# Parts of a modulation section placed between the output projection's groups, and zero matmuls in norm 2

## What was changed

In layer 0 parts 0, 1 and 2 of the filler section are made behind groups 1, 2 and 3 of the output projection; before, part 0 stood behind group 3, part 1 behind the norm's sums and part 2 behind the router. In layer 1 part 0 is made behind group 1 and part 1 behind group 3; before, they stood behind group 3 and behind the norm's sums. Nine matmuls of zeros (`warm`), which layer 1 had behind its router, are now made in layer 0 as well, where part 2 was. Part 3 of layer 0 stays where it was.

```diff
                 fill = last_section(l)
+                last = section_slots(*fill) - 1
                 for i in range(4):
                     w = landed(("out", l, i // 2)).rearrange("p (k n) -> p k n", k=KD)
                     bank = begin((("mix", i), l))
...
                         section_columns(l, 2)
                     else:
                         raw_logits(l, i - 1)
-                section_rows(*fill, 0)
+                        if i <= last:
+                            section_rows(*fill, i - 1)
+                if last == 1:
+                    section_rows(*fill, 1)
                 pe.wait_ge(part_ready, l + 1)
                 norm_sums(("ssq2", l), sq2, 2 * l + 1, (0,), True, False)
                 raw_logits(l, 3)
                 norm_sums(("ssq2", l), sq2, 2 * l + 1, (6, 7), False, True)
-                section_rows(*fill, 1)
-
                 bank = begin(("router", l))
...
-                if l + 1 < DEPTH:
-                    section_rows(*fill, 2)
-                else:
-                    warm((("tok", 3), l), 9)
+                warm((("tok", 3), l), 9)
                 token_rows(0)
```

## What the kernel has to compute

```python
for l in range(DEPTH):                                  # DEPTH = 2
    sh1, sc1, gt1, sh2, sc2, gt2 = _modulation(c, w_mod[l], b_mod[l])   # silu(c) @ w_mod + b_mod
    h = _rmsnorm(x, g_mix[l]) * (1 + sc1) + sh1
    ...                                                 # projection, attention, mLSTM scans
    x = x + gt1 * _mixer_out(att, h_ml, og, g_mh[l], w_out[l])          # output projection
    h = _rmsnorm(x, g_ffn[l]) * (1 + sc2) + sh2         # norm 2
    x = x + gt2 * _moe(h, w_router, b_router, w_e_gate[l], w_e_up[l], w_e_down[l])  # 16 experts
```

## Where the time went without the edit

| what | value |
|---|---|
| time, median of 3 runs (lowest to highest) | 820.68 us (819.59 to 820.82) |
| profiled execution: its own time | 823.76 us |
| profiled execution: span | 822.0 us |
| PE busy | 774.2 us (94%) |
| mean DMA rate over the span | 352 GB/s |
| chain that ended last: PE / DMA / DVE | 83% / 8% / 5% |
| idle of PE before the gate and up matmuls of the experts (L1047, ring blocks), all of both layers | 8.5 us |

### One profiled run, no edit

The page is one execution under the profiler, slowest core; times in us unless marked ns, Lnnn a source line. Parts: engine busy times, 40 slices in busy tenths (PEclk is TensorE's granted clock), DMA queues, the critical chain, the costliest instruction groups (busy, mean ns, idle before and its releaser), DMA issues.

```text
span 822.0 us, 10865 instructions
## 1 busy us (share of the span) xinstructions
PE 774.2 (94%) x4663; PEld 408.6 (50%) x4663; DVE 267.8 (33%) x513; ACT 188.5 (23%) x382; POOL 54.0 (7%) x65
## 2 busy tenths in 40 slices
PE   3799999999999999998889999999999999999986
PEld 2265556785534443444343746688653444344423
DVE  0203165614422233212232303871442323212223
ACT  3221135504311110110032212370431211011101
POOL 0040060100100000000000003300010000000000
PEclk9799999999999999999999999999999999999999
DMA  8998449996999999999999955329569999999991
GB/s 352 387 358 328 181 173 406 382 429 260 419 430 427 427 428 425 430 425 430 424 411 390 371 190 198 117 95 428 220 242 428 430 427 427 428 424 430 425 420 63
DMA packets 41090, 289.42 MB, mean 352 GB/s; under 512 B 3336, under 2 KB 5696, under 8 KB 23632
## 3 DMA queue, kind: packets, MB, share of 16 engines
q1 hardware_dynamic: 39312, 285.30, 84.8%
q0 software_dynamic: 1488, 3.31, 1.2%
q10 hardware_dynamic: 240, 0.08, 0.0%
HBM read 286.31 MB, written 2.37 MB: 351 GB/s over the span
## 4 chain that ended last, share of the span: by engine, by line
PE 83%; DMA 8%; DVE 5%; ACT 2%; issue 2%; SPq 1%; DVEq 0%; ACTq 0%
PE ps L1047 25%; PE ps L711 16%; PE ps L1069 13%; PE ps L965 7%; DMA ring<-in_w_e_down 5%; PE ps L1033 4%; PE ps L723 3%; PE ps L605 3%; DMA ring<-in_w_mod 3%; PE ps L1080 2%; DVE xT L1521 1%; PE ps L1056 1%; PE ps L841 1%; PE ps L866 1%; PE ps L667 1%
## 5 line engine op out<-in xcount | busy, mean ns | idle before, releaser
L1047 PE MATMUL ps<-ring,xe 128*64 128x512 f32 x720 | 208.4, 604 | 8.5 <-issue 8.4
L711 PE MATMUL ps<-ring,hT 128*128 128x512 f32 (+1 forms) x320 | 129.8, 567 | 2.7 <-ACT hT L1234 2.7
L1047 PEld LDWEIGHTS ps<-ring,xe 128*64 128x64 f32 x720 | 66.7, 139 | 126.0 <-issue 126.0
L1069 PE MATMUL ps<-ring,ex 128*32 128x512 f32 x736 | 99.0, 593 | 1.8 <-ACT ex L1425 0.9
L711 PEld LDWEIGHTS ps<-ring,hT 128*128 128x128 f32 x320 | 62.6, 197 | 67.4 <-issue 61.6
L1047 PE MATMUL ps<-beside,xe 128*64 128x512 f32 x208 | 71.9, 603 | 2.8 <-issue 2.7
L1847 DVE COPY ye<-ps 64x512 f32<-64x512 f32 x16 | 10.9, 683 | 155.8 <-PE ps L1069 155.8
L1069 PEld LDWEIGHTS ps<-ring,ex 128*32 128x32 f32 x736 | 28.8, 110 | 57.2 <-issue 56.1
L965 PE MATMUL ps<-hT,ring 128*128 128x256 f32 x256 | 57.1, 381 | 0.0
L1831 DVE RECIPROCAL ex<-ex 128x512 f32<-128x512 f32 x16 | 53.6, 3352 | 0.5
L965 PEld LDWEIGHTS ps<-hT,ring 128*128 128x128 f32 x256 | 48.0, 190 | 7.2 <-issue 0.8
(11 more groups left out here) (269 smaller groups left out, 764.9 us busy)
## 6 DMA issues: line engine op xcount, KB each, us to landing
ring<-in_w_mod SPq DMA_DIRECT2D x24, 2048.0 KB, 12.5
ring<-in_w_e_up SPq DMA_DIRECT2D x23, 2048.0 KB, 20.3
ring<-in_w_e_down SPq DMA_DIRECT2D x23, 2048.0 KB, 23.1
ring<-in_w_e_gate SPq DMA_DIRECT2D x22, 2048.0 KB, 21.7
ring<-in_w_in SPq DMA_DIRECT2D x10, 2048.0 KB, 23.3
beside<-in_w_e_gate SPq DMA_DIRECT2D x8, 2048.0 KB, 21.4
beside<-in_w_e_down SPq DMA_DIRECT2D x7, 2048.0 KB, 18.8
beside<-in_w_e_up SPq DMA_DIRECT2D x5, 2048.0 KB, 20.5
```

What stands on the lines that cost most here:

```text
L711: mm = pe.matmul(bank[:, 0:width], hT[:, k, b * P:(b + 1) * P], w[:, k, :], start=(k == 0), stop=(k == KD - 1))
L1047: mm = pe.matmul(bank[64 * j:64 * j + 64, :], xe[:, k, c:c + PLACES], w[j][:, k, :], start=(k == 0), stop=(k == KD - 1))
L1069: mm = pe.matmul(bank[32 * g:32 * g + 32, :], hidT[:, k, c:c + SLOTS], w[j][:, k, half * 512:(half + 1) * 512], start=(k == 0), stop=(k == ...
```

## Forecast, written ahead of the run

The end of group 3 was taken to bound both norm 2's chain and the weight stream, without slack to absorb delay. Delays of 3.84 and 1.93 us summed to 5.8 us on 820.7 us: forecast 826.5 us, range 824.5 to 829.0.

## Measured

Slower: a run takes 0.86% more time than it did.

The kernel became slower: 828.6 us median of 12 runs (824.6 to 833.2) against 820.6 us (12 runs, 819.0 to 827.6). The ratio is 1.0086 with a 95% interval of 1.0065 to 1.0108, that is 7.1 us (5.3 to 8.9). The profiled execution took 826.7 us, with a span of 824.8 us.

The account below looks back on a forecast made before the run.

Parts of the forecast that it names:

- the sum of 5.8 us: Delay ahead of group 3's end: 3.84 us for two parts in layer 0 plus 1.93 us for one in layer 1.
- the prediction's core: End of output projection's group 3 releases norm 2's serial chain and the stalled DMA stream; ending later moves both, 5.8 us.
- What the change removes behind group 3: Behind group 3: slot still holds a part, norm-sums part filled a wait, part 2 swapped for similar-length zeros; saves nothing.
- Early release of the parts' slots: DMA queue: slots freed earlier don't help, since it issues in order and stands at the block waiting for group 3.
- The rival: Experts: 8.5 us idle hides the delay if the stream catches up; about 821 us; chance within 0.2% 0.06.
- The gap and the clock: Before the router: some 2.3 us unfilled may lower the granted clock and stretch token rows, up to about 1.5 us a layer.

## Afterwards

### Why the prediction was right, and what it mis-sized

It forecast 826.5 us (824.5 to 829.0) from 820.7 us; 828.6 us was measured, 7.1 us (5.3 to 8.9) above before by the ratio. The mechanism was right. That the sum of 5.8 us came as near as it did is partly luck: it held 0.6 us too much for the delay, and nothing for a rest of some 2 us that was named only as a risk.

**Main cause: the last group of the output projection ends later, and both norm 2 and the weight stream hang on it.** This was the prediction's core, and the runs bear it out. With nothing but zero matmuls put ahead of groups 2 and 3 in layer 0 and of group 2 in layer 1, and every part left in its old place, the kernel was 5.9 us (4.4 to 7.4) slower, most of the change's 7.1 us (5.3 to 8.9). The profiles place the loss: from the first group to the experts layer 0 went from 48.55 to 52.05 us and layer 1 from 48.20 to 49.93 us. No run delays the stream alone. One execution of the changed kernel shows that the chain alone moves the stream as well: a fall of the clock ahead of the experts made the chain 1.55 us longer, the stream's rate fell to 229 GB/s from 223 to 227 us (389 GB/s in another execution of the same kernel), and the last gate and up block of layer 0 was used 212.8 us behind the stream's restart, where the other seven profiles have 211.2 to 212.2 us.

**The size of the delay was off by a tenth.** The sum took 1.92 us for each of the three parts that now stand ahead of group 3, the length of a part's row in the timeline, and came to 5.8 us. Set between two groups a part lengthens the chain by 1.72 us, less than its row, which overlaps those of its neighbours; the two layers together gave 5.2 us.

**What the change removes behind group 3 saved nothing**, as forecast: in the profiles the experts started by the whole delay later, to within 0.2 us, but for the one execution just told. The taken part (1.92 us) had run while TensorE waited for the root: the wait grew from 0.44 to 2.29 us.

**Early release of the parts' slots didn't help**, as forecast. The queue stood at the block that waits for group 3, with 0 GB/s ahead of it, and then issued four blocks at once in layer 0 where two had gone before. In all eight profiles the first matmuls on the last gate and up block of layer 0 stand 211.2 to 212.8 us behind the restart of the stream, the longest being the execution told above, whether that came at 189 or at 196 us. The stream runs at the same rate before and after (427 GB/s each from 212 to 404 us) and carries the delay to their end.

**The rival, that the experts' waits for DMA hide the delay, is refuted** by the times: 4.7 to 7.2 us of loss (no interval reaches below 3.1 us) in every kernel that delays group 3, with the parts or with zeros, where it allowed 1 us. The equal ends of layer 0 in the first two profiles (423.11 and 423.15 us) looked like it. They came from falls of the clock that the profiled execution of before had ahead of that point and the other hadn't: one in the projections (22.52 us for what took 20.84 us after) and one in the last expert pair (32 matmuls in 8.78 us, 7.09 us after) make up 3.4 us, and the delay in layer 0 was 3.5 us.

**The gap and the clock: the risk was real, its price isn't settled.** The prediction named the unfilled stretch ahead of the router and up to 1.5 us a layer. TensorE did idle 2.29 us there, and the granted clock fell to its lower level (1.2 of 2.4 GHz) behind it in all five such gaps of three profiles: eight of the zero matmuls behind them took 2.7 to 3.6 us. It fell in none of the nine places in which the stretch was filled (nine took 2.1 us). In two of the three profiles of layer 0 (one of the changed kernel and the one with the change in layer 0 alone) the clock was 0.76 on average from 200 to 207 us, and the fall cost the path at most 0.2 us, as it used up 0.77 us that TensorE had to spare ahead of the experts; in the third, of the changed kernel again, the clock was 0.51 over the same stretch, and that cost 1.55 us. By the times, taking the filling away alone gave +3.0 us (1.0 to 5.0), with zeros put back +1.5 us (0 to 3.0); the whole change gave +7.1 and +7.2 us, with zeros in the gap +4.7 us (3.1 to 6.2). These pairs put the gap at 1.5 and 2.4 us, and zeros ahead of the groups, the same delay without a gap, at 1.2 us (7.1 less 5.9). About 2 us would close the sum (5.2 + 2 = 7.2 us), but each pair of intervals overlaps, so this price is likely, not shown. The clocks of the single runs say more than their times: a mean granted clock of 0.985 or less stands beside 15 of the 38 runs of kernels that leave the stretch empty, and beside 5 of the 82 runs of the others, the kernel before among them. The empty stretch lowers the clock, then, but not in every execution, and the fastest runs of the changed kernel (824.6 us) are as fast as those with the same delay and no gap (824.6 and 825.6 us). Clock falls elsewhere, in the waits at the end of the experts, blur the price: the experts of layer 0 took 210.75 to 215.29 us from one profile to the next.

The Trainium skill, page "TensorE: Matmul & The Clock Gate", section "What's actually happening", states that the clock has two levels only, and that how many matmuls meet the lower one differs between runs of one kernel. The traces agree on the second point: from 200 to 207 us of layer 0 the mean granted clock was 0.51 in one execution of the changed kernel and 0.76 in another.

### What to carry to other kernels

Find the instruction whose end releases both a serial chain and a stalled in-order queue, and put no filler ahead of it. Work that fills a wait is free there and costs its length on the chain (here 1.72 us a part) on a busy stretch. Moving it from the one to the other can cost twice, once as delay and once as an empty wait that can lower TensorE's clock. An early release of a buffer is worth nothing while the queue stands at another block ahead of it.

### What the runs showed of the hardware that was not expected

- An idle stretch of 1.31 us ahead of the router was enough once for the clock to fall (0.57 from 198 to 202 us in the kernel before with most of the part behind the norm's sums left out), while 1.72 us in layer 1 of the same execution was not followed by a fall. Late in the experts of layer 0 a wait of 2.96 us was followed by a fall in the profile before, and one of 2.98 us at the same place wasn't in the profile after.
- A fall cost the path at most 0.2 us where it was short and a wait of 0.77 us stood behind it, and 1.7 us on a block of expert matmuls: 32 gate and up matmuls took 8.78 us with it and 7.09 us without.
- The fall can take much more of a stretch in one execution than in the next (0.51 against 0.76 over the same 7 us), so one profile doesn't price a gap. Nor does the spread of the times: it was 8.6 us with the gap, 3.9 and 6.9 us in the two kernels with the same delay and no gap, but 8.6 us in the kernel before as well.
